# Second mixer of a two-layer decoder step: order of the input projection's blocks, of the convolution taps, and of the value projection

### Which function is being tuned?

```python
def odd_mixer(h, pos0, pool_st, conv_st, w_in, pool_w, pool_scale, cw, cb, cng, cnb, w_out):
    u, ga, gb = jnp.split(h @ w_in, [POOL_WIDTH, POOL_WIDTH + CONV_WIDTH], axis=-1)
    ...
    pooled = jnp.concatenate(parts, axis=-1) - u.astype(F32)
    pooled = jnp.einsum('blgc,gcd->blgd', pooled.reshape(bsz, seq, POOL_GROUPS, POOL_GROUP_DIM),
                        pool_w.astype(F32)).reshape(bsz, seq, POOL_WIDTH) * pool_scale.astype(F32)
    glu = ga * jax.nn.sigmoid(gb)
    g_full = jnp.concatenate([conv_st.astype(glu.dtype), glu], axis=1)
    ...
    c = causal_dwconv(g_full, cw, cb).astype(F32)
    mu = jnp.mean(c, axis=-1, keepdims=True)
    var = jnp.mean(jnp.square(c - mu), axis=-1, keepdims=True)
    c = jax.nn.silu((c - mu) * lax.rsqrt(var + EPS) * cng.astype(F32) + cnb.astype(F32))
    mixed = jnp.concatenate([pooled, c], axis=-1).astype(h.dtype)
    return (mixed @ w_out, new_pool, new_conv)
```

### What does the change do?

The projection's blocks now come as ga, gb, ga, gb, u, u, so that the gated product of tiles 0 and 1 is formed after the fourth tile and that of 2 and 3 after the eighth. From the fifth tile to the eleventh, DVE issues 3 or 6 taps of conv tiles 0 and 1 behind each eviction (36 of all 120) and two of the four sample convolutions. The two tail transposes of PE go behind the key projection. Two of the four value blocks stay in the mixer, one before "mu" and one between "mu" and "var"; the other two go between the query spreads of cross-attention, behind samples 5 and 7. The load order of weights follows, and the first expert weights get other places and waits.

```diff
@@ -31,6 +31,7 @@
 DOWN = ((0, 2), (2, 2), (4, 2), (6, 2), (8, 2), (10, 2), (12, 1), (13, 1))
 CHUNKS = 24
 MOE_RING = 16
+WIN1_COLS = (512, 1024, 768, 1280, 0, 256)
 ROWS = (3 * NE + 1) * CAP
 WINDOWS = (2, 4, 8, 16)
 PST = max(WINDOWS) - 1
@@ -141,11 +142,15 @@
         block("f1", w["ffn_w1"][0], b * SLOT_N, SLOT_N, b, full)
         block("f3", w["ffn_w3"][0], b * SLOT_N, SLOT_N, b, full)
     whole("f2", w["ffn_w2"][0], DM, [(0, 8), (8, 8), (16, 6)])
-    whole("win1", w["w_in_odd"][0], 1536, full)
+    for b, n0 in enumerate(WIN1_COLS):
+        block("win1", w["w_in_odd"][0], n0, SLOT_N, b, full)
     whole("xk1", w["xattn_k"][1], DM, full)
-    whole("xv1", w["xattn_v"][1], DM, full)
+    for b in (0, 1):
+        block("xv1", w["xattn_v"][1], b * SLOT_N, SLOT_N, b, full)
     whole("wout1", w["w_out_odd"][0], DM, full)
     whole("xq1", w["xattn_q"][1], DM, full)
+    for b in (2, 3):
+        block("xv1", w["xattn_v"][1], b * SLOT_N, SLOT_N, b, full)
     whole("xo1", w["xattn_o"][1], DM, full)
     return items
 
@@ -219,8 +224,8 @@
         r += [("S", l, lt, hp) for lt in range(2) for hp in range(2)]
         for b in range(NB):
             r += [("qb", l, b, j) for j in range(2)]
-            if l == 0 and b % 2:
-                r += [("xv0", b // 2, 0), ("xv0", b // 2, 1)]
+            if b % 2 and (l == 0 or b >= 4):
+                r += [(f"xv{l}", b // 2, 0), (f"xv{l}", b // 2, 1)]
         r += [("PT", l, lt, hp) for lt in range(2) for hp in range(2)]
         r += [("sT", l)] + [("ao", l, t) for t in range(KT)]
         r += [("pT", l), ("aoT", l)] + lin_x(f"xo{l}", FFN_NORM[l])
@@ -232,8 +237,9 @@
     g += memory_rows(1)
     g += [("ost", j) for j in range(3)]
     g += lin_x("f2", ODD_NORM)
-    g += lin_ss("win1", 12, ODD_NORM) + [("tail1",), ("tail2",)]
-    g += mem_k(1) + [("pw", i) for i in range(4)] + mem_v(1) + [("mu",), ("var",)]
+    v1 = mem_v(1)
+    g += lin_ss("win1", 12, ODD_NORM) + mem_k(1) + [("tail1",), ("tail2",)] + [("pw", i) for i in range(4)]
+    g += v1[:2] + [("mu",)] + v1[2:4] + [("var",)]
     g += lin_x("wout1", CROSS_NORM[1])
     g += cross(1)
     g += [("logit",)] + [("htok", c, j) for c in range(3) for j in range(2)] + [("rank",)]
@@ -590,15 +596,15 @@
                 pick = slice(m, m + 1) if isinstance(m, int) else bass.ds(m, 1)
                 sp.dma_start(xe[0:CAP, :], xg_slots[:, pick, :].rearrange("s n d -> s (n d)")).then_inc(sem("rows_in"), 16)
 
-            full(sp, ("xv1", 3, 1))
+            full(sp, ("wout1", KT - 1))
+            sp.wait_ge(sem("odd_out"), 64)
             for j in range(2):
                 expert_load(0, j, j)
-            full(sp, ("wout1", KT - 1))
-            sp.wait_ge(sem("odd_out"), 64)
-            for j in range(2, 4):
+            full(sp, ("S", 1, 1, 1))
+            expert_load(0, 2, 2)
+            full(sp, ("xv1", 3, 1))
+            for j in range(3, 5):
                 expert_load(0, j, j)
-            full(sp, ("S", 1, 1, 1))
-            expert_load(0, 4, 4)
             sp.wait_ge(sem("aos_done"), 2)
             for j in range(5, 10):
                 expert_load(0, j, j)
@@ -788,6 +794,7 @@
             load(xg[0:whole_, :].rearrange("(c p) d -> p c d", p=P), blank.unsqueeze(1).to_broadcast([P, ROWS // P, DM]), "rows_cleared")
             load(xg[whole_:ROWS, :], blank[0:ROWS - whole_, :], "rows_cleared")
             pool.wait_ge(sem("odd_raw"), 4)
+            taken(pool, ("win1", 11))
             nc.gpsimd.tensor_copy(tl1[:, :, 0:15], up[:, :, NP:NP + 15])
             nc.gpsimd.tensor_copy(tl1[:, :, 15:23], us[:, :, :, PST])
             nc.gpsimd.tensor_copy(tl2[:, :, 0:30], gp[:, :, NP:NP + 30])
@@ -1212,8 +1219,8 @@
                         o = begin(("qb", l, b, j))
                         r = 2 * (b % 2) + j
                         end(("qb", l, b, j), mm(o, picked_row(r, b), qstok[32 * r:32 * r + NB, j * 512:(j + 1) * 512], start=True, stop=True))
-                    if l == 0 and b % 2:
-                        tokmajor("xv0", [b - 1, b])
+                    if b % 2 and (l == 0 or b >= 4):
+                        tokmajor(f"xv{l}", [b - 1, b])
                 n = 0
                 for lt in range(2):
                     for hp in range(2):
@@ -1290,21 +1297,22 @@
 
 
             linear("win1", 6, [8], h_in, ready=ODD_NORM)
+            memory_k(1)
             pe.wait_ge(sem("tail1_ready"), 1)
             for key, src, n in ((("tail1",), tl1, 23), (("tail2",), tl2, 38)):
                 o = begin(key)
                 for t in range(4):
                     ins = tr(o[0:n, t * P:(t + 1) * P], src[:, t, :], ident)
                 end(key, ins)
-            memory_k(1)
             pe.wait_ge(sem("ost_in"), 64)
             pe.wait_ge(sem("pooled"), 4)
             for g in range(OT):
                 o = begin(("pw", g))
                 end(("pw", g), mm(o[:, 0:T], pw[:, g, :], pooled[:, g, :], start=True, stop=True))
-            tokmajor("xv1")
+            tokmajor("xv1", range(2))
             pe.wait_ge(sem("conv_taps"), OT * (CK - 1))
             sumsq(("mu",), lambda k: mixo[:, OT + k, :], OT, T)
+            tokmajor("xv1", range(2, 4))
             pe.wait_ge(sem("csq_ready"), 1)
             sumsq(("var",), lambda k: csq[:, k, :], OT, T)
             pe.wait_ge(sem("conv_act"), 4)
@@ -1588,8 +1596,7 @@
                             ins = af(Pr[:, 2 * lt + hp, q, :], bank(key)[:, q * ML:(q + 1) * ML], ACT.Exp, scale=1.0 / 16,
                                      bias=nmx[:, c:c + 1], accum_out=rsum[:, c:c + 1])
                         free(key, ins)
-                if l == 0:
-                    memory_out("xv0", Vt)
+                memory_out(f"xv{l}", Vt, range(8) if l == 0 else range(4, 8))
                 act.wait_ge(sem("smx_ready"), l + 1)
                 free(("sT", l), af(Ps[0:32, :], bank(("sT", l))[0:32, 0:ML], ACT.Exp, scale=1.0 / 16, bias=nms, accum_out=rss))
                 for t in range(KT):
@@ -1612,21 +1619,22 @@
             gains("f2", "mix", KT)
             norm(ODD_NORM)
             for t in range(OT):
-                taken(act, ("win1", 8 + t))
+                taken(act, ("win1", 4 * (t // 2) + 2 + t % 2))
                 af(csq[:, t, :], csq[:, t, :], ACT.Sigmoid).then_inc(sem("gb_done"), 1)
-            for t in range(OT):
-                act.wait_ge(sem("odd_raw"), t + 1)
-                af(mixo[:, OT + t, 0:NP], gp[:, t, 0:NP], ACT.Identity, scale=gain("ccw", t), bias=gain("ccb", t))\
-                    .then_inc(sem("ctap0"), 1)
+                if t % 2:
+                    for g in (t - 1, t):
+                        act.wait_ge(sem("odd_raw"), g + 1)
+                        af(mixo[:, OT + g, 0:NP], gp[:, g, 0:NP], ACT.Identity, scale=gain("ccw", g), bias=gain("ccb", g))\
+                            .then_inc(sem("ctap0"), 1)
+            memory_k(1)
             for key, dst, n in ((("tail1",), tok1, 23), (("tail2",), tok2, 38)):
                 full(act, key)
                 free(key, af(dst[0:n, :], bank(key)[0:n, :], ACT.Copy))
-            memory_k(1)
             for g in range(OT):
                 key = ("pw", g)
                 full(act, key)
                 free(key, af(mixo[:, g, :], bank(key)[:, 0:T], ACT.Copy, scale=gain("pscale", g)))
-            memory_out("xv1", Vt)
+            memory_out("xv1", Vt, range(4))
             full(act, ("var",))
             free(("var",), af(rstd[:], bank(("var",))[:, 0:T], ACT.Sqrt, scale=1.0 / 512, bias=eps[:, 0:1]))
             for t in range(OT):
@@ -2139,23 +2147,65 @@
             memory_norm(1)
             add_x("f2")
             root_inverse(ODD_NORM)
+            dve.wait_ge(sem("rows_cleared"), 32)
+            taps = {t: 0 for t in range(OT)}
+            tapped = [0]
+            last = {}
+
+            def tap(t):
+
+                k = taps[t] + 1
+                if k == 1:
+                    dve.wait_ge(sem("ctap0"), t + 1)
+                else:
+                    dve.wait_ge(sem("conv_taps"), last[t])
+                v.scalar_tensor_tensor(out=mixo[:, OT + t, 0:NP], in0=gp[:, t, k:k + NP], scalar=gain("ccw", 4 * k + t),
+                                       in1=mixo[:, OT + t, 0:NP], op0=ALU.mult, op1=ALU.add).then_inc(sem("conv_taps"), 1)
+                taps[t] = k
+                tapped[0] += 1
+                last[t] = tapped[0]
+
+            def some_taps(count, tiles):
+
+                for _ in range(count):
+                    t = min(tiles, key=lambda t: taps[t])
+                    if taps[t] < CK - 1:
+                        tap(t)
+
+            def sample_taps(t):
+
+                cw = par[:, COL["ccw"] + t:COL["ccw"] + 4 * CK:4]
+                step(v.tensor_tensor(prods[:, :, :], gs[:, t, :, :], cw.unsqueeze(1).to_broadcast([P, NB, CK]), ALU.mult))
+                step(v.tensor_reduce(mixo[:, OT + t, NP:T], prods[:, :, :], AX, ALU.add))
```

(57 more changed lines are left out.)

### What does the profiler show before the change?

The page is one execution under the profiler, slowest core; times in us unless marked ns, Lnnn a source line. Parts: engine busy times, 40 slices in busy tenths (PEclk is TensorE's granted clock), DMA queues, the critical chain, the costliest instruction groups (busy, mean ns, idle before and its releaser), DMA issues.

```text
span 1625.4 us, 22293 instructions
## 1 busy us (share of the span) xinstructions
PE 1481.6 (91%) x9382; PEld 1020.6 (63%) x9382; DVE 477.1 (29%) x1304; ACT 201.2 (12%) x419; POOL 125.5 (8%) x155
## 2 busy tenths in 40 slices
PE   7998989799998999999999898868998998998993
PEld 5886666488875888878878684553443443443441
DVE  3345466441271311141169327130000000000003
ACT  2122021201121100000011211020000000000001
POOL 3003321400010200000000001010000000000001
PEclk9998787799998999999999896878999999999997
DMA  9643452374484895434444257636998998998962
GB/s 276 215 133 96 144 147 72 91 259 151 160 292 149 283 394 185 149 117 149 155 131 157 88 197 259 252 110 219 381 402 318 381 398 336 375 401 334 373 242 90
DMA packets 184778, 368.30 MB, mean 227 GB/s; under 512 B 9139, under 2 KB 117963, under 8 KB 184528
## 3 DMA queue, kind: packets, MB, share of 16 engines
q1 hardware_dynamic: 162600, 292.47, 50.6%
q0 software_dynamic: 19264, 71.22, 12.6%
q10 hardware_dynamic: 2816, 3.15, 0.6%
HBM read 339.12 MB, written 28.49 MB: 226 GB/s over the span
## 4 chain that ended last, share of the span: by engine, by line
PE 86%; DVE 6%; issue 2%; DMA 2%; POOL 1%; ACT 1%; ACTq 0%; POOLq 0%; SPq 0%; DVEq 0%
PE psum L863 31%; PE psum L1390 13%; PE psum L1275 10%; PE psum L1172 7%; PE psum L1396 6%; PE psum L1429 6%; PE psum L1435 3%; DVE ring L2083 1%; DMA ring<-in_cache_mem_v_dram 1%; PE psum L1239 1%; PE psum L1206 1%; PE psum L1017 1%; DVE ring L1873 1%; PE psum L1407 1%; PE psum L1323 0%
## 5 line engine op out<-in xcount | busy, mean ns | idle before, releaser
L863 PE MATMUL psum<-hT,ring 128*128 128x264 f32 x1168 | 274.4, 398 | 2.7 <-issue 1.6
L863 PEld LDWEIGHTS psum<-hT,ring 128*128 128x128 f32 x1168 | 227.9, 196 | 51.2 <-issue 9.4
L863 PE MATMUL psum<-arena,ring 128*128 128x264 f32 x992 | 229.5, 395 | 9.3 <-ACT arena L1634 5.0
L863 PEld LDWEIGHTS psum<-arena,ring 128*128 128x128 f32 x992 | 193.1, 195 | 44.5 <-ACT arena L1634 5.8
L1275 PE MATMUL psum<-hT,ring 128*128 128x264 f32 x704 | 157.0, 386 | 0.0
L1275 PEld LDWEIGHTS psum<-hT,ring 128*128 128x128 f32 x704 | 133.8, 190 | 22.9
L1390 PE MATMUL psum<-ring,arena 128*64 128x384 f32 (+1 forms) x704 | 137.2, 541 | 0.0
L1172 PE MATMUL psum<-ring,arena 128*128 128x256 f32 x512 | 114.0, 384 | 0.0
L1747 DVE TENSOR_TENSOR arena<-psum,rstd 128x264 f32<-128x264 f32 (+3 forms) x117 | 44.0, 394 | 233.6 <-PE psum L1275 118.8
L1172 PEld LDWEIGHTS psum<-ring,arena 128*128 128x128 f32 x512 | 98.3, 193 | 16.7 <-issue 3.0
L1390 PEld LDWEIGHTS psum<-ring,arena 128*64 128x64 f32 x704 | 49.1, 137 | 80.0 <-issue 80.0
(11 more groups left out here) (419 smaller groups left out, 1294.2 us busy)
## 6 DMA issues: line engine op xcount, KB each, us to landing
ring<-in_moe_w_dram SPq DMA_DIRECT2D x72, 1024.0 KB, 10.3
arena<-in_moe_w_dram SPq DMA_DIRECT2D x40, 1024.0 KB, 7.6
ring<-in_moe_w_dram SPq DMA_DIRECT2D x44, 768.0 KB, 9.3
ring<-in_ffn_w_dram SPq DMA_DIRECT2D x30, 1024.0 KB, 5.4
ring<-in_w_in_even_dram SPq DMA_DIRECT2D x22, 1024.0 KB, 5.4
ring<-in_cache_mem_k_dram POOLq DMA_DIRECT2D x16, 1024.0 KB, 8.0
ring<-in_cache_mem_v_dram POOLq DMA_DIRECT2D x16, 1024.0 KB, 6.7
arena<-in_moe_w_dram SPq DMA_DIRECT2D x20, 768.0 KB, 7.3
```

The costliest lines, as they stand in the source:

```text
L863: ins = mm(outs_[m][0:mw, 0:T], wv[:, k, m * mw:(m + 1) * mw], rhs(base + k), start=(base + k == 0), stop=(kc == len(chunks) - 1 and k == ...
```

### How long did it take before?

| | us |
|---|---|
| time, median of 3 (lowest to highest) | 1618.24 (1614.21 to 1618.81) |
| the profiled execution's own time | 1627.19 |
| its span in the profile | 1625.4 |
| PE busy / DVE busy / ACT busy over the span | 1481.6 / 477.1 / 201.2 |
| input projection of the second mixer, PE, first to last matmul | 784.72 to 828.05 |
| DVE's taps, first to last | 845.80 to 893.40 |
| value projection, PE | 867.10 to 894.89 |
| output projection, first matmul | 908.48 |
| cached keys of the second layer on DVE, first product | 977.72 |
| attention over the prompt's values (`ao`), first matmul | 1005.48 |
| first expert matmul | 1106.17 |

### What did the forecast say?

The prediction took VectorE's taps and TensorE's value products, ending almost together in the second mixer, as the bound. An output projection 14 us earlier, less 2.5 us lost in cross-attention, gains 11.5 us: 1607 us, range 1601 to 1613.

### Did it help?

The kernel now needs 0.74% less time.

The changed kernel takes 1604.9 us (median of 4, 1602.81 to 1607.88) beside 1617.62 us for the kernel before: ratio 0.9926, 95% interval 0.9904 to 0.9948. Run again on another occasion it gave 1607.34 beside 1619.76 us, ratio 0.9925 (0.9901 to 0.9950).

A forecast was written before the change was run, and what follows sets the result against it.

The forecast's parts named there:

- moving only one of the two would bring nothing: Second mixer: VectorE's taps and TensorE's value products end almost together, so shortening just one list gains no time.
- The taps end 18.7 us earlier: Second mixer, VectorE: 36 taps, two sample convolutions and the gated products leave the stretch behind the last eviction; end near 875.
- The idle time ahead of the evictions: Input projection, VectorE: 3.13 us idle before an eviction holds the six taps (2.4 us) put there.
- TensorE waits ahead of the mean: Second mixer: with only two value products ahead of the mean, TensorE is there by about 869 and waits.
- The output projection starts 14 us earlier: Second mixer's end: 18.7 us from taps, less 4 for products between the sums, less a slower mean.
- the slow mean: Second mixer, TensorE: the mean's sums run slower after the wait, bringing 14 to 15 us down to 14.
- The moved products cost 2.5 us in cross-attention: Cross-attention: four moved products (13.8 us) delay the transposes about 4 us; `ao` matmuls shrink by up to 2.
- The delay ahead of the attention over the prompt's values: Cross-attention: moved products finish a few us behind VectorE's last sample and delay the transposes by about 4 us.
- The matmuls of that attention: Cross-attention: the 10.04 us of `ao` matmuls shrink by up to 2, as TensorE is busier before them.
- TensorE mostly waits for VectorE there: Cross-attention: the four moved products (13.8 us) fall where TensorE mostly waits for VectorE.
- Nothing later changes: Behind cross-attention: no further gain or loss, so 14 less 2.5 leaves 11.5 us gained.

### Why the prediction held, and where its terms were off

The forecast was 1607 us (1601 to 1613), a gain of 11.5 us; 1604.9 us were measured, a gain of 12.7 (8 to 16 by the interval of the ratio).

**The main cause.** Before the change two engines finished their lists for the mixer within 1.5 us of each other: VectorE its last convolution tap at 893.40 us, TensorE its eighth value product at 894.89. The change shortens both, and it takes both. With the early taps and sample convolutions put back behind the pooling sums and everything else left changed, TensorE waited 24.3 us for VectorE and the kernel took 1622.4 us beside 1619.6 before (ratio 1.0019). With the early taps and the new block order left in and TensorE's order put back, VectorE waited 17.6 us for TensorE and the kernel took 1616.2 beside 1619.8 (0.9979). With both the kernel takes 1604.9 beside 1617.6 (0.9926). The stretch from the input projection's first matmul to the output projection's first one says the same: 123.8 us before, 124.6 and 119.2 with one half, 107.4 with both. On top of VectorE's half, moving the tails behind the key projection and two value products between the sums brought 7.0 us (119.2 to 112.3), and moving half of the value products to cross-attention another 4.8 (112.3 to 107.4). The forecast also said that moving only one of the two would bring nothing. That held for TensorE's side; VectorE's side alone brought 4.5 us of the stretch, because the gated products moved out of the way of the tail copies: TensorE waited 1.9 us for those instead of 3.5, and what stood behind that wait ran 2.8 us faster.

**The taps end 18.7 us earlier.** 18.6 were measured. The idle time ahead of the evictions held the taps put there: of 3.13 us, 0.56 are left behind six taps, and TensorE's projection took no longer. Over this projection VectorE had been busy for 8.1 of 43.4 us and is now for 26.8 of 43.3; in the 39.0 us behind it VectorE had been busy for 37.5. The Trainium skill, "Perfetto Trace Analysis", Optimization Strategy, says that interleaving regimes with different most-contended engines may improve performance; the runs agree, with TensorE's order changed as well.

**TensorE waits ahead of the mean.** It does, for 7.2 us, where the forecast places give about 6 (taps at 875, TensorE at 869). That makes VectorE the path up to the mean, and four more products there cost less than their length: with the whole value projection back in the mixer the stretch to the output projection grew by 4.8 us, not by 13.8.

**The output projection starts 14 us earlier.** It was 16.3 us earlier; this term was too small. The mean's sums start 20.0 us earlier, not 18.7, since before they had stood 1.5 us behind the taps for TensorE's sake. From there, the slow mean costs 1.8 us (the forecast left 0.7 for it) and the two products between the sums 4.0 (6.9 less the 2.9 of waiting that they fill). The step that was left out is the variance, whose slow 3.9 us the forecast named but did not count as won back: behind two products it runs at the full granted clock and takes 1.8 us instead of 3.9, which gives back 2.1. 20.0 - 1.8 - 4.0 + 2.1 = 16.3.

**The moved products cost 2.5 us in cross-attention.** Beside the kernel before it was 0.7. The delay ahead of the attention over the prompt's values was 4.2 us, as forecast (about 4): VectorE waited 2.1 us for the last query spread behind the first moved products, which took 10.0 us at a granted clock of 0.71, and 1.9 us for the transposes. The matmuls of that attention shrank by 2.9 us and not by 2, as the granted clock there was 1.00 instead of 0.71, and what follows them got another 0.6 us shorter. But with all value products put back in the mixer and the rest of the change left in, this part took 55.5 us, and with TensorE's whole order put back 55.5 too, where the kernel before took 57.1 with the same order of work there: those attention matmuls ran at 0.82 and 0.83 instead of 0.71. Beside these two variants the moved products cost 2.2 to 2.3 us, so that the 0.7 is as low as it is only because the kernel before ran those matmuls at a lower clock; why it did is not shown. That TensorE mostly waits for VectorE there was not in the rows either: before, it was counted busy for 22.3 of 29.0 us, at a granted clock of 0.57.

**Nothing later changes.** In the stretch up to the first expert matmul this was nearly so: 1.0 us less. But the whole stretch, from the input projection's first matmul to the first expert matmul, is 17.1 us shorter, in two profiles of each kernel (321.5 and 321.3, 304.3 and 304.3), and the time only 12 to 13. So the total came close to the forecast because the stretch gained more than was forecast (17.1, not 11.5) and some 4 us of it do not show in the time. To that extent the close total is luck. Where the 4 us go is open. Outside the stretch the two profiles of the kernel before spent 1304.0 and 1302.8 us, those of the changed one 1296.7 and 1301.9, so no profile shows a loss there. But both profiled executions of the kernel before (1627.2 and 1626.0 us) lie 6 to 10 us above its medians, and all the altered kernels gained less in time than in the stretch, by 2 to 5 us. Either something that they share costs this outside the stretch, or a typical execution of the kernel before spends less than 321 us in it. Two executions of the changed kernel that lie 5 us apart in time have the same stretch, which speaks against the second; no run decides.

**What the change leaves.** The two value products between the sums are on the path, while the wait ahead of the mean is empty. With both put ahead of the mean the wait fell from 7.2 to 0.3 us, the stretch to the output projection from 107.4 to 103.7, and the time to 1602.6 us beside 1619.6 (ratio 0.9892, 0.9869 to 0.9915); the stretch shows the gain, while the intervals of this ratio and of the change's overlap.

### What carries over to other kernels?

Where two engines end a stage within a microsecond or two of each other, cost a change by both lists: shortening one moves the wait to the other. Look for the idle slots of the second engine in the stage before, and fill a wait of the first with work only where the wait is at least as long as that work: here two products of 6.9 us in a wait of 2.9 cost 4 us and won back 2.1 in the sum behind them, and in a wait of 7.2 us they cost nothing. After a wait, price the next matmuls from rows that also follow a wait.

### What did the runs show of the hardware?

In this stage the lower granted clock behind a short wait cost nearly as much as the wait: 2.1 us behind 2.9, 2.8 us behind 3.5, and nothing behind 1.9. After 2.9 us without a matmul the eight matmuls of "var" ran at 0.50 (1.2 GHz) and took 3.90 us, behind dense products at 1.00 (2.4 GHz) 1.80. In the kernel before, the tails behind a wait of 3.5 us ran at 0.50 and took 1.90 us, and the 128 matmuls of the key projection, which come next, took 29.77 us at 0.93 on average; behind a wait of 1.9 us the tails ran at 1.00 and took 1.05 us, and the key projection 27.79, as it did with no wait ahead of it. Of the 4.5 us that VectorE's half of the change gained alone, 2.8 were such slower matmuls and only 1.6 the wait itself.
